# An earlier bank copy on ScalarE and a later first scan on VectorE in the mix stage of a hybrid layer

**Profile.** How to read it: one execution, slowest core, us unless ns; L and a number is a source line. 1 busy time by engine, 2 the same in 40 slices (tenths; PEclk the granted TensorE clock), 3 DMA queues, 4 the chain that set the end, 5 groups by cost and what they waited for, 6 DMA issues and landing times.

```text
span 824.2 us, 12511 instructions
## 1 busy us (share of the span) xinstructions
PE 815.0 (99%) x4292; PEld 704.3 (85%) x4292; DVE 507.1 (62%) x672; ACT 440.4 (53%) x655; POOL 29.1 (4%) x30
## 2 busy tenths in 40 slices
PE   8999999999999999999999999999999999999997
PEld 8887888888888888888888899999999888888885
DVE  4776666665585655665784688777776533333335
ACT  6557777776664443444243657666676632233332
POOL 1640000000000000000000000000000000000000
PEclk8999999999999999999999999999999999999999
DMA  9951433326096666676437031333333423322302
GB/s 320 348 159 33 118 109 108 107 78 182 26 271 190 201 188 178 193 204 178 128 127 231 1 103 52 103 102 102 103 109 119 155 103 102 99 82 99 102 1 102
DMA packets 132895, 109.52 MB, mean 133 GB/s; under 512 B 4460, under 2 KB 117252, under 8 KB 132868
## 3 DMA queue, kind: packets, MB, share of 16 engines
q1 hardware_dynamic: 132772, 109.12, 44.3%
q10 hardware_dynamic: 64, 0.02, 0.0%
q0 software_dynamic: 32, 0.02, 0.0%
HBM read 107.04 MB, written 2.10 MB: 132 GB/s over the span
## 4 chain that ended last, share of the span: by engine, by line
PE 94%; DVE 2%; ACT 1%; DMA 1%; issue 1%; SPq 0%; ACTq 0%; DVEq 0%
PE ps L438 31%; PE ps L439 30%; PE ps L440 30%; PE ps L1488 1%; DMA graw<-in_w_gate_i_dram 1%; PE ps L1509 0%; DMA erows<-in_b_mod_dram 0%; PE ps L1653 0%; PE ps L1496 0%; DVE sp L1075 0%; PE ps L1522 0%; DVE w_lo L1143 0%; PE ps L1625 0%; PE ps L1626 0%; PE ps L1535 0%
## 5 line engine op out<-in xcount | busy, mean ns | idle before, releaser
L438 PE MATMUL ps<-ht_hi,w_hi 128*128 128x512 f32 x448 | 175.5, 392 | 0.0
L439 PE MATMUL ps<-ht_lo,w_hi 128*128 128x512 f32 x448 | 174.7, 390 | 0.0
L440 PE MATMUL ps<-ht_hi,w_lo 128*128 128x512 f32 x448 | 174.4, 389 | 0.0
L1051 DVE TENSOR_TENSOR w_lo<-raw,w_hi 128x1024 fp32r<-128x1024 f32 x100 | 121.9, 1223 | 57.0 <-ACT w_hi L653 55.1
L653 ACT ACTIVATE w_hi<-raw 128x1024 fp32r<-128x1024 f32 x96 | 100.4, 1050 | 32.6 <-PE ps L440 30.9
L438 PEld LDWEIGHTS ps<-ht_hi,w_hi 128*128 128x128 f32 x448 | 84.3, 188 | 18.7 <-issue 1.0
L438 PE MATMUL ps<-w_hi,hd_hi 128*128 128x512 f32 x256 | 99.6, 389 | 0.0
L439 PE MATMUL ps<-w_lo,hd_hi 128*128 128x512 f32 x256 | 99.6, 389 | 0.0
L440 PE MATMUL ps<-w_hi,hd_lo 128*128 128x512 f32 x256 | 99.6, 389 | 0.0
L440 PEld LDWEIGHTS ps<-ht_hi,w_lo 128*128 128x128 f32 x448 | 84.3, 188 | 17.8
L439 PEld LDWEIGHTS ps<-ht_lo,w_hi 128*128 128x128 f32 x448 | 84.3, 188 | 17.1
(11 more groups left out here) (234 smaller groups left out, 1504.0 us busy)
## 6 DMA issues: line engine op xcount, KB each, us to landing
raw<-in_w_in_dram SPq DMA_DIRECT2D x48, 512.0 KB, 4.8
modraw<-in_w_mod_dram SPq DMA_DIRECT2D x32, 512.0 KB, 4.0
raw<-in_w_mlp_down_dram SPq DMA_DIRECT2D x32, 512.0 KB, 3.3
up_raw<-in_w_mlp_up_dram SPq DMA_DIRECT2D x56, 256.0 KB, 3.5
mod_raw<-in_w_mod_dram SPq DMA_DIRECT2D x32, 256.0 KB, 7.3
xs<-in_x_dram SPq DMA_DIRECT2D x8, 512.0 KB, 5.7
raw<-in_w_a_out_dram SPq DMA_DIRECT2D x8, 512.0 KB, 5.3
raw<-in_w_b_out_dram SPq DMA_DIRECT2D x8, 512.0 KB, 5.6
```

The source lines that it names most:

```text
L438: nc.tensor.matmul(dst, l_hi, r_hi, start=first, stop=False, skip_group_check=chained)
L439: nc.tensor.matmul(dst, l_hi, r_lo, start=False, stop=False, skip_group_check=chained)
L440: return nc.tensor.matmul(dst, l_lo, r_hi, start=False, stop=last, skip_group_check=chained)
L1051: V.tensor_tensor(w_lo[:, slot, :], raw[:, slot, :], f(w_hi[:, slot, :]), ALU.subtract).then_inc(w_lo_ready, 1)
```

**Timings so far.**

| | before |
|---|---|
| median of 3 runs | 826.83 us (826.06 to 827.29) |
| the profiled execution's own time | 826.06 us |
| its span | 824.2 us |
| granted TensorE clock, mean | 0.994 |
| TensorE busy | 815.0 us, 99% of the span |
| VectorE busy | 507.1 us, 62% |
| ScalarE busy | 440.4 us, 53% |
| share of TensorE in the chain that ended last | 94% |

**Task.**

```python
def hybrid_mixer(h, w_in, ...):
    proj = h @ w_in                      # (512, 1024) @ (1024, 7 * 1024)
    b_a, c_a, v_a, x_b, g_b, u_a, u_b = jnp.split(proj, SPLITS, axis=-1)
    y_a = b_a * causal_dwconv(c_a * v_a, conv_a_w, conv_a_b)        # 3 taps
    x_b = causal_dwconv(x_b, conv_b_w, conv_b_b)                    # 4 taps
    y_b = rg_lru(x_b, w_gate_r, b_gate_r, w_gate_i, b_gate_i, lru_lambda) * jax.nn.gelu(g_b)
    m = jax.nn.sigmoid(u_a) * (y_a @ w_a_out) + jax.nn.sigmoid(u_b) * (y_b @ w_b_out)
    return m @ w_o

def rg_lru(x, w_r, b_r, w_i, b_i, lam):
    r = jax.nn.sigmoid(block_diag_linear(x, w_r, b_r))    # 8 heads of 128 channels
    i = jax.nn.sigmoid(block_diag_linear(x, w_i, b_i))
    log_a = -LRU_C * r * jax.nn.softplus(-lam)
    a = jnp.exp(log_a)
    mult = jnp.sqrt(-jnp.expm1(2.0 * log_a))
    return chunked_linear_scan(a, mult * (i * x))         # h_t = a_t h_(t-1) + b_t
```

**Modification.** ScalarE's copy of x_b's bank becomes a step of its own, ahead of the recurrence of the block before; the last tap of xc reads the copy in SBUF. TensorE may overwrite the x_b bank after the copy and no longer waits for the tap. On VectorE, in the unrolled blocks, the multiply and scan of the recurrence move from behind the taps of xc to behind xc_lo, g_lo and the weight split; this acts in block 1 alone (in block 0 there is no scan to place). The loop's blocks keep the scan where it was.

```diff
@@ ScalarE
-            def mix(n, after_xb, splits):
-
-                xb_bank = bank(n, 0)
+            def copy_xb(n):
+
                 act.wait_ge(unit_done, done(n, 0))
                 wait(act, xc_conv, 3 * n)
-                A(xbp[:, KB - 1:], ps[:, xb_bank, :], ACT.Copy).then_inc(xb_copied, 1)
+                A(xbp[:, KB - 1:], ps[:, bank(n, 0), :], ACT.Copy).then_inc(xb_copied, 1)
+
+            def mix(n, after_xb, splits):
+
                 wait(act, ix_ready, n)
-                A(xc[:, :], ps[:, xb_bank, :], ACT.Identity, scale=cols[:, ds(C_BW + (KB - 1) * NB + n, 1)],
+                act.wait_ge(xb_copied, n + 1)
+                A(xc[:, :], xbp[:, KB - 1:], ACT.Identity, scale=cols[:, ds(C_BW + (KB - 1) * NB + n, 1)],
                   bias=cols[:, ds(C_BB + n, 1)]).then_inc(xc_tap, 1)
...
             act.wait_ge(const_ready, 6)
+            copy_xb(0)
             mix(0, lambda: None, (8, None, 9, 10))
             act.wait_ge(sp_step, SP_STEPS + 1)
+            copy_xb(1)
             recurrence(0)
             mix(1, lambda: recurrence_root(0), (None, 11, None, None))
             with act.Fori(2, NB) as n:
+                copy_xb(n)
                 split_hi(4 * n + RING, 0)
                 recurrence(n - 1)
                 mix(n, lambda: recurrence_root(n - 1), (None,) + tuple(4 * n + RING + j for j in range(1, RING)))
@@ VectorE
-                after_conv()
+                if not first:
+                    after_conv()
                 dve.wait_ge(xc_hi_ready, n + 1)
...
                 if splits[1] is not None:
                     split_lo(splits[1], splits[1] % RING if isinstance(n, int) else 1)
+                if first:
+
+                    after_conv()
                 dve.wait_ge(ca_tap, n + 1)
@@ TensorE
             def mix(n):
-                pe.wait_ge(xc_tap, n)
+                pe.wait_ge(xb_copied, n)
                 column_unit(4 * n, 0, ht_hi, ht_lo, 0)
...
-            pe.wait_ge(xc_tap, 1)
+            pe.wait_ge(xb_copied, 1)
             column_unit(8, 0, ht_hi, ht_lo, 0)
...
-            pe.wait_ge(xc_tap, 2)
+            pe.wait_ge(xb_copied, 2)
             column_unit(11, 3, ht_hi, ht_lo, 3)
...
-            gate(0, (xc_tap, c_copied, cv_ready, ya_f32), NB, lambda: gates(NB - 1), lambda: None)
+            gate(0, (xb_copied, c_copied, cv_ready, ya_f32), NB, lambda: gates(NB - 1), lambda: None)
```

**Predicted.** The prediction took TensorE to bound the mix stage, with one wait of about 0.7 us to win. VectorE's 1.2 us delay was added to the base, 826.8 + 1.2 = 828.0 us, the copy adding nothing; range 826.4 to 828.8 us.

**Effect.** New time over old: 1.0017, so close to no change.

Over 12 runs each the changed kernel takes 827.68 us (median) and the kernel before 826.53 us. The ratio is 1.0017, with a 95% interval of 1.0009 to 1.0025: a small loss, 0.7 to 2.1 us by the interval, clear of noise. One of the 12 runs of the kernel before took 2899.13 us; the ratio is taken without it, and without it the median of before is 826.42 us.

What follows compares the result with a forecast made beforehand.

Steps and rivals of the forecast that it cites:

- What there was to win: Second block's gates, TensorE's only mix-stage wait for VectorE: about 0.7 us, which the change removes; g_lo ready near 80.9.
- What the move costs: VectorE, second block: w_lo's split 0.7 us earlier, then 1.86 us of multiply and scan; everything after it 1.2 us later.
- Where it lands: Third block: no room, unit 13 of the projections starts 1.2 us late; the 0.7 us won only lengthens waits there.
- That it is neither paid back nor grows: Later blocks: VectorE runs ahead of TensorE with no wait left, so the 1.2 us loss stays as it is.
- The sum: Whole kernel: 826.8 + 1.2 = 828.0 us, slightly over 0.1% slower.
- That the copy gives nothing: xb copy on ScalarE: 0.5 us goes in ahead of the recurrence, comes out behind; xc's last tap costs about the same.
- the copy's 0.5 us stays in the chain: Copy not given back behind the recurrence: adds 0.5 us, 828.5 us or more; slower by over 0.2% had chance 0.24.
- slack in the third block: Late chain finds slack in the third block, so the 0.7 us won stands: 826.1 us; no separate chance given.

**Why the prediction was right.**

The main cause of the measured outcome (827.68 us against 826.53, ratio 1.0017, 1.0009 to 1.0025) is that the moved multiply and scan came out of a gap of VectorE and went into its busy stretch. The product of block 1 (ca times the B columns in PSUM), which releases ScalarE's ya_hi and behind it the next recurrence, then started 1.2 us later, and TensorE waited that much longer in the third block, for the operands of its gates. With the scan's move alone, and the bank copy left as it was, the kernel took 827.84 us (1.0019, 1.0010 to 1.0028); with the copy's move alone 826.26 us (1.0004, 0.9995 to 1.0013), beside 826.24 us before. With the whole change, but the scan one step further back, behind the product, it took 825.85 us (0.9992, 0.9983 to 1.0001). Below, the second block is block 1 and the third block 2; unit 12 and unit 13 are the first two column units of the projection for block 3, and TensorE runs them on either side of block 2's gates. Since the traces differ in when the stage begins, times are also counted from ScalarE's first g_hi, the rounding of the first gate weights (61.76 us before, 62.02 after).

- *What there was to win.* The prediction said that TensorE waits in the mix stage once, about 0.7 us, at the gates of the second block, and that the change removes this. It does: in the trace after, these gates start with no wait, behind a g_lo that starts at 80.79 us instead of 81.47.

- *What the move costs.* It said that VectorE loses the work that filled its wait for ScalarE's xc_hi and w_hi, so that the split of w_lo comes 0.7 us earlier and all behind it 1.2 us later. The trace after has the two holes, 0.76 us ahead of xc_lo and 0.23 us ahead of w_lo, and the scan behind them. ScalarE's idle time ahead of ya_hi went from 3.50 to 4.67 us, 1.17 us more.

- *Where it lands.* It said that the third block has no room, since unit 13 starts on VectorE's w_lo, and that the 0.7 us won earlier is only added to the waits there. The weight loads' wait at the third block's gates went from 0.37 to 2.40 us while the 0.90 us at the second block's gates went away: 1.13 us more in sum. Counted from the first g_hi, unit 13 started 1.27 us later than before. The forecast was 1.2 us. In the traces of all five kernels (before, after and the three variants) unit 13 starts 16.84 to 16.90 us after block 1's product, so the product's delay arrives there whole.

- *That it is neither paid back nor grows.* From 104 to 241 us TensorE is busy without a break in both traces, with 606 matmul records in each, and the span is 1.6 us longer where unit 13 was 1.53 us late (0.3 us of both is a later start of the stage).

- *The sum.* It was 826.8 + 1.2 = 828.0 us. The loss came out at 1.15 us by the medians (0.7 to 2.1 us by the interval) and 1.27 us in the traces; that the forecast lies 0.3 us above the measured 827.68 us is its base, the median of three runs, where twelve runs gave 826.53 us.

- *That the copy gives nothing.* It said that 0.5 us goes in ahead of the recurrence and comes out behind it, and that the last tap costs about the same from SBUF. Counted from the first g_hi, the last tap of xc in block 1 started 13.08 us later before (74.84 - 61.76) and 13.10 us later after (75.12 - 62.02); the tap took 0.77 us from PSUM and 0.80 us from SBUF. What the prediction did not say is that the early release of the x_b bank does act: with the scan's move alone, 1.96 us of idle stood ahead of unit 12, whose bank the tap still held. The early copy removes that wait, but the gates behind unit 12 need operands that come no earlier, and the sum of the weight loads' waits from the second block's gates to unit 13 is nearly the same (2.72 us with the copy's move, 2.77 us without).

- *The two other outcomes that it named.* One was that the copy's 0.5 us stays in the chain. The time of the kernel with the copy alone, 826.26 us, does not exclude so little by itself (its interval reaches 1.1 us above before); its trace does, where unit 13 starts 39.75 us after the first g_hi, against 39.67 before. The other was slack in the third block, by which 0.7 us would have been won. There is none in any of the five traces, where unit 13 waits 0.32 us for w_lo each time; the 0.6 us that the variant with the scan behind the product wins in its trace came with a product that itself started 0.63 us earlier than before (22.19 against 22.82 us from the first g_hi).

"Perfetto Trace Analysis" of the Trainium skill, section "Optimization Strategy", advises finding the gaps of the engine in question, finding what it waits for, and making that dependency start sooner. The trace agrees for the one gap: with g_lo earlier (80.79 us against 81.47), the 0.90 us of the weight loads' waiting at the second block's gates closed. What the rearrangement delayed was the larger term in this kernel: 2.03 us of waiting opened one block on.

**What to carry to other kernels.**

When work is moved off the way of one wait, look at what it filled: if its engine was about to wait anyway, the work costs there only what it outlasts the wait by (here 1.86 us of multiply and scan held w_lo up by some 0.7 us), and behind the wait it costs its whole length. Follow the engine from the new place to the next thing that another engine waits for, one block further than the wait that is closed. And an early release of a buffer is worth nothing, as here, where the same engine needs, a few microseconds later, another operand that comes no sooner.

**What the runs showed of the hardware that was not expected.**

The chain of the mix stage starts when the first gate weights land. In the profiles of the five kernels (before, after, the copy's move alone, the scan's move alone, the scan behind the product) ScalarE sat idle ahead of the first g_hi for this load 0.67 to 1.28 us, with the same program up to there but for small differences, and its first ya_hi followed 5.23 us after that g_hi in every one; two of the rows, of the kernel before and of the one with the copy alone:

```profile
61.76 0.42 ACT L716 ACTIVATE g_hi<-graw 128x256 fp32r<-128x256 f32 x1 [1.25 <-DMA graw<-in_w_gate_i_dram]
```

```profile
61.03 0.42 ACT L716 ACTIVATE g_hi<-graw 128x256 fp32r<-128x256 f32 x1 [0.67 <-DMA graw<-in_w_gate_i_dram]
```

In the profile with 0.67 us the weight loads' waits from the second block's gates to unit 13 were 0.33 us shorter in sum than before (1.26 against 1.59 us): g_lo of the second block came 0.69 us earlier (80.78 against 81.47 us), while TensorE's last matmul ahead of these gates started only 0.31 us earlier (80.78 against 81.09). The median gained nothing (826.26 us beside 826.24). In single traces some tenths of a microsecond of this stage are thus the landing of one load; counted from the first g_hi, unit 13 starts in these two kernels within 0.1 us of each other.
